# Mask, maximum and copy of the attention scores in one VectorE pass, and a layer loop written out

### What is the reference?

```python
def masked_softmax(logits, mask):
    p = jax.nn.softmax(jnp.where(mask, logits.astype(jnp.float32), NEG_INF), axis=-1)
    return jnp.where(mask, p, 0.0)
...
    def block(args):                      # MLA, blocks of 128 queries
        i, qi = args
        qpos = i * Q_BLOCK + jnp.arange(Q_BLOCK)
        logits = jnp.einsum('bqhd,bkhd->bhqk', qi, k) * scale
        p = masked_softmax(logits, kpos[None, :] <= qpos[:, None])
        return jnp.einsum('bhqk,bkhd->bqhd', p.astype(v.dtype), v)
...
        ps = masked_softmax(ls, tok_mask[:, :, None])     # NSA, selected
        pw = masked_softmax(lw, mw)                       # NSA, window
...
    for l in range(DEPTH):
        ...
        x = x + jnp.concatenate([o_mla, o_nsa], axis=-1) @ w_out[l]
        x = x + conv_ffn(rms_norm(x, ffn_norm[l]), w_up[l], conv_w[l], conv_b[l], w_down[l])
```

### Which lines change?

The mask product on TensorE goes. VectorE makes one pass per head that reads the scores in PSUM and a mask as wide as the scores (zeros, then the triangle), writes minus their sum to SBUF and gives its minimum, which is minus the row maximum. ScalarE takes the exponential in place in SBUF with scale -1. The score banks are released by that pass, and the wait for the `probs` buffer moves from ScalarE to VectorE. The layer loop becomes a Python loop on all five engines, so the instructions stand twice in the program. `kpe_r` moves into a buffer that is free at that time.

```diff
-        ident_b = sb("ident_b", [P, P], BF16)
-        causal = sb("causal", [P, P])
-        causal_b = sb("causal_b", [P, P], BF16)
+        causal = sb("causal", [P, S])
...
-            with act.Fori(0, L) as l:          # also sync, gpsimd, vector, tensor
+            for l in range(L):
...
                 def exps(u):
                     n = (unit(u)[0] + 1) * P
                     act.wait_ge(max_done, at(max_done, l, u + 1))
-                    if u >= 3:
-                        act.wait_ge(t_done, at(t_done, l, u - 2))
-                    sc = score_banks(u)
                     for s in range(2):
-                        last = activate(probs[:, u % 3, s, 0:n], sc[:, s, :], ACT.Exp,
+                        row = probs[:, u % 3, s, 0:n]
+                        last = activate(row, row, ACT.Exp, scale=-1.0,
                                         bias=nmax[:, u % 4, s:s + 1], accum_out=rsum[:, u % 4, s:s + 1])
...
                 def row_max(u):
                     n = (unit(u)[0] + 1) * P
                     dve.wait_ge(sc_done, at(sc_done, l, u + 1))
-                    v.tensor_reduce(nmax[:, u % 4, :], score_banks(u), AX, ALU.max, negate=True)\
-                        .then_inc(max_done, 1)
+                    if u >= 3:
+                        dve.wait_ge(t_done, at(t_done, l, u - 2))
+                    sc = score_banks(u)
+                    for s in range(2):
+                        last = v.tensor_tensor_reduce(probs[:, u % 3, s, 0:n], sc[:, s, :], causal[:, S - n:S], -1.0, -NEG,
+                                                      ALU.add, ALU.min, nmax[:, u % 4, s:s + 1])
+                    last.then_inc(max_done, 1)
...
                 def scores(u):
                     if u >= 2:
-                        pe.wait_ge(exp_done, at(exp_done, l, u - 1))
+                        pe.wait_ge(max_done, at(max_done, l, u - 1))
...
-                        if u < U_MLA or 2 * n > S:
-                            last = mm(sc[:, s, n - P:n], ident_b[:, :], causal_b[:, :], start=False, stop=True)
-                    if u >= U_MLA and 2 * n <= S:
-                        last = mm(sc[:, :, n - P:n], ident_b[:, :],
-                                  causal_b[:, :].unsqueeze(1).broadcast_to([P, 2, P]), start=False, stop=True)
```

More of the change, by code:

```diff
@@ L270, in hybrid_layers @@
         kpe_t = sb("kpe_t", [P, 2, T, ROPE])
-        kpe_r = sb("kpe_r", [P, T, 2, ROPE])
         attn = ExitStack()
@@ L285, in hybrid_layers @@
         ffn.close()
+        kpe_r = pts[1][:, 0, :, 0:2 * ROPE].rearrange("p t (a b) -> p t a b", a=2)
         rows = pts[0][:, 0, :, :].rearrange("p a (b c) -> p (a b) c", c=P)
@@ L442, in _ @@
                 load_x(t)
-            with sp.Fori(0, L) as l:
+            for l in range(L):
                 w_in = a["w_in"][bass.ds(l, 1), :, :].rearrange("o (k p) n -> p (o k) n", p=P)
@@ L587, in rotate @@
                 return tt(v, m0, m1, ALU.add)
-            with pool.Fori(0, L) as l:
+            for l in range(L):
                 ch.layer(l)
@@ L681, in _ @@
             act.dma_start(ident[:, :], a["c_ident"]).then_inc(ident_loaded, 16)
-            for tile, name in consts:
+            act.dma_start(causal[:, S - P:S], a["c_causal"]).then_inc(const_loaded, 16)
+            for tile, name in consts[1:]:
                 act.dma_start(tile[tuple(slice(None) for _ in tile.shape)], a[name]).then_inc(const_loaded, 16)
@@ L702, in _ @@
             act.wait_ge(const_ready, 3)
-            with act.Fori(0, L) as l:
+            for l in range(L):
                 ch.layer(l)
@@ L950, in _ @@
             v.memset(ps[:, :, :], 0.0).then_inc(const_ready, 1)
-            dve.wait_ge(ident_loaded, 16)
-            v.tensor_copy(ident_b[:, :], ident[:, :]).then_inc(const_ready, 1)
+            v.memset(causal[:, 0:S - P], 0.0).then_inc(const_ready, 1)
             def norm_rows(l, w, t, final=False):
@@ L986, in add_x @@
                 tt(xt, xt, ps[:, 2 * t:2 * t + 2, :], ALU.add).then_inc(x_done, 1)
-            with dve.Fori(0, L) as l:
+            for l in range(L):
                 ch.layer(l)
@@ L1021, in _ @@
                 dve.wait_ge(const_loaded, 16 * len(consts))
-                v.tensor_copy(causal_b[:, :], causal[:, :])
                 evac_chunk(0)
@@ L1310, in _ @@
             pe.wait_ge(const_ready, 4)
+            pe.wait_ge(ident_loaded, 16)
             pe.sem_inc(out_acc, CREDIT["out_acc"])
@@ L1320, in norm_transpose @@
                     last.then_inc(tp_done, 1)
-            with pe.Fori(0, L) as l:
+            for l in range(L):
                 def win_first(t):
@@ L1443, in scores @@
                             c = 4 * (pair % 2) + 2 * s
-                            mm3(sc[:, s, :], [qs[:, c, qt], qs[:, c + 1, qt]], [ks[:, c, 0:n], ks[:, c + 1, 0:n]],
-                                True, False)
+                            last = mm3(sc[:, s, :], [qs[:, c, qt], qs[:, c + 1, qt]],
+                                       [ks[:, c, 0:n], ks[:, c + 1, 0:n]], True, True)
                         else:
@@ L1448, in scores @@
                             c = 4 * (h // GROUP) + 2 * branch
-                            first = s == 0 or 2 * n > S
-                            mm(sc[:, s, :], qs[:, h, qt], ks[:, c, 0:n], start=first, stop=False)
-                            mm(sc[:, s, :], qs[:, h, qt], ks[:, c + 1, 0:n], start=False, stop=False)
-                        if u < U_MLA or 2 * n > S:
-                            last = mm(sc[:, s, n - P:n], ident_b[:, :], causal_b[:, :], start=False, stop=True)
-                    if u >= U_MLA and 2 * n <= S:
-                        last = mm(sc[:, :, n - P:n], ident_b[:, :],
-                                  causal_b[:, :].unsqueeze(1).broadcast_to([P, 2, P]), start=False, stop=True)
+                            one_bank = 2 * n <= S
+                            mm(sc[:, s, :], qs[:, h, qt], ks[:, c, 0:n], start=s == 0 or not one_bank, stop=False)
+                            last = mm(sc[:, s, :], qs[:, h, qt], ks[:, c + 1, 0:n], start=False,
+                                      stop=s == 1 or not one_bank)
                     last.then_inc(sc_done, 1)
@@ L1576, in _ @@
                     if s in (U + 1, U + 2):
-                        pe.wait_ge(exp_done, at(exp_done, l, U))
+                        pe.wait_ge(max_done, at(max_done, l, U))
                         pe.wait_ge(lo_done, split(l, POS_WOUT))
```

### What does the profiler show before the change?

How to read it: one execution, slowest core, us unless ns; L and a number is a source line. 1 busy time by engine, 2 the same in 40 slices (tenths; PEclk the granted TensorE clock), 3 DMA queues, 4 the chain that set the end, 5 groups by cost and what they waited for, 6 DMA issues and landing times.

```text
span 1412.0 us, 20009 instructions
## 1 busy us (share of the span) xinstructions
PE 1314.2 (93%) x6754; PEld 1067.9 (76%) x6754; DVE 755.6 (54%) x1200; ACT 648.9 (46%) x1171; POOL 69.7 (5%) x153
## 2 busy tenths in 40 slices
PE   5997888999999999999999978799999999999995
PEld 5995665678888888888889856566888888887884
DVE  6446567735555555533363656775455555564333
ACT  4335466634554544423352545576255445443232
POOL 1013001001000000000000401100000000000000
PEclk9998999999999999999999998999999999999998
DMA  6320100033333333332133110000333333333311
GB/s 205 114 84 1 61 1 1 16 105 80 104 97 89 90 108 100 105 100 94 51 101 95 53 59 2 1 16 16 104 105 89 90 108 99 89 92 117 95 54 59
DMA packets 121493, 107.69 MB, mean 76 GB/s; under 512 B 3875, under 2 KB 110981, under 8 KB 121425
## 3 DMA queue, kind: packets, MB, share of 16 engines
q1 hardware_dynamic: 119200, 102.71, 24.0%
q0 software_dynamic: 1360, 3.45, 0.9%
q10 hardware_dynamic: 864, 0.66, 0.1%
HBM read 104.71 MB, written 2.10 MB: 76 GB/s over the span
## 4 chain that ended last, share of the span: by engine, by line
PE 82%; DVE 8%; issue 5%; ACT 4%; DMA 1%; SPq 0%; DVEq 0%; ACTq 0%
PE ps L1306 24%; PE ps L1308 23%; PE ps L1307 23%; PE ps L1466 3%; PE ps L1501 3%; ACT probs L786 2%; DVE probs L1115 1%; DMA raw<-in_w_in_dram 1%; PE ps L1450 1%; DVE x L986 1%; ACT probs_t L796 1%; PE ps L1451 1%; DVE nmax L1097 1%; PE ps L1490 1%; DVE qf L1073 1%
## 5 line engine op out<-in xcount | busy, mean ns | idle before, releaser
L1306 PE MATMUL ps<-ht_hi,w_hi 128*128 128x512 f32 (+2 forms) x776 | 299.5, 386 | 20.4 <-DVE k_operand L1139 5.3
L1308 PE MATMUL ps<-ht_hi,w_lo 128*128 128x512 f32 (+2 forms) x776 | 298.1, 384 | 0.0
L1307 PE MATMUL ps<-ht_lo,w_hi 128*128 128x512 f32 (+2 forms) x776 | 297.8, 384 | 0.0
L534 DVE TENSOR_TENSOR w_lo<-raw,w_hi 128x1024 fp32r<-128x1024 f32 (+4 forms) x196 | 218.1, 1141 | 104.4 <-ACT w_hi L527 96.3
L527 ACT ACTIVATE w_hi<-raw 128x1024 fp32r<-128x1024 f32 (+4 forms) x196 | 186.5, 982 | 109.1 <-PE ps L1308 103.8
L1251 DVE SCALAR_TENSOR_TENSOR conv<-ps,cols,conv 128x510 f32<-128x510 f32 (+1 forms) x176 | 127.7, 746 | 179.9 <-ACT conv L890 173.8
L1306 PEld LDWEIGHTS ps<-ht_hi,w_hi 128*128 128x128 f32 x776 | 146.7, 189 | 48.9 <-issue 17.5
L1308 PEld LDWEIGHTS ps<-ht_hi,w_lo 128*128 128x128 f32 x776 | 146.8, 189 | 28.1
L1307 PEld LDWEIGHTS ps<-ht_lo,w_hi 128*128 128x128 f32 x776 | 146.7, 189 | 27.0
L1306 PE MATMUL ps<-w_hi,ht_hi 128*128 128x430 f32 (+1 forms) x392 | 147.8, 377 | 5.3 <-DVE ht_lo L973 4.7
L1308 PE MATMUL ps<-w_hi,ht_lo 128*128 128x430 f32 (+1 forms) x392 | 145.4, 371 | 0.0
(11 more groups left out here) (182 smaller groups left out, 1693.5 us busy)
## 6 DMA issues: line engine op xcount, KB each, us to landing
raw<-in_ffn_w_up_dram SPq DMA_DIRECT2D x88, 512.0 KB, 4.5
raw<-in_ffn_w_down_dram SPq DMA_DIRECT2D x44, 512.0 KB, 3.6
raw<-in_w_in_dram SPq DMA_DIRECT2D x32, 430.0 KB, 3.5
raw<-in_w_out_dram SPq DMA_DIRECT2D x16, 512.0 KB, 4.4
raw<-in_nsa_cmp_w_dram SPq DMA_DIRECT2D x8, 512.0 KB, 4.2
x<-in_x_dram SPq DMA_DIRECT2D x4, 512.0 KB, 6.4
out_dram<-probs SPq DMA_DIRECT2D x4, 512.0 KB, 2.6
raw<-in_mla_w_uq_dram SPq DMA_DIRECT2D x4, 384.0 KB, 3.4
```

Source lines behind the costliest of these rows:

```text
L534: last = nc.vector.tensor_tensor(d(w_lo)[:, :, d0:d1], r(raw)[:, :, r0:r1], d(w_hi)[:, :, d0:d1].bitcast(F32), ALU.subtract)
L1306: mm(o, lhs[0], rhs[0], start=start, stop=False)
L1307: mm(o, lhs[0], rhs[1], start=False, stop=False)
L1308: return mm(o, lhs[1], rhs[0], start=False, stop=stop)
```

### How fast was the old version?

| | before |
|---|---|
| median of 3 runs | 1412.97 us (1409.4 to 1413.98) |
| profiled execution, its own time | 1413.73 us |
| its span | 1412.0 us |
| granted TensorE clock, mean | 0.978 |
| busy: PE, DVE, ACT | 1314.2, 755.6, 648.9 us |
| DMA, mean over the span | 76 GB/s |

### Faster or slower?

About level: a run takes 0.17% less time than it did.

| | before | after |
|---|---|---|
| median, 20 runs each | 1413.02 us (1408.78 to 1414.58) | 1411.05 us (1406.08 to 1412.43) |
| ratio of the times | | 0.9983, 95% interval 0.9975 to 0.9991 |
| span of the profiled execution | 1412.0 us | 1410.1 us |
| granted TensorE clock, profiled execution | 0.978 | 0.975 |
| busy: PE, DVE, ACT | 1314.2, 755.6, 648.9 us | 1297.8, 762.8, 654.0 us |

The account below looks back on a forecast made before the run. Attention was taken as bounded by TensorE late, with VectorE nearly as loaded in the mixed part. The terms summed to 2 x (-4 - 2 + 3 - 1.5) = -9 us, or 1404; the forecast was 1405 us, range 1392 to 1421.

Parts of the forecast that it names:

- mask products out: Attention: 80 mask products removed per layer, 0.08 us each, 6 us a layer, about 4 of it on the path.
- score banks released earlier: Attention: scores no longer wait for the exponentials of unit u-2, a gain of 2 us a layer.
- two passes on VectorE: Attention: passes and accumulator reads add 0.3 to 0.55 us a unit, mostly hidden late; 3 us a layer charged in mixed part.
- loop written out: Layer loop: register targets become constants and the jump goes, a gain of 1.5 us a layer.
- Late attention is near TensorE's limit: Late attention: TensorE comes closest to the limit, PE busy 8.76 of 9.79 us per four NSA units.
- the prediction's strongest way to a slower kernel: VectorE becomes the pacer: 53 us of added DVE work, half on the path against 13 us of savings, about 1426 us.
- ScalarE about the same: Attention: ScalarE's work stays about the same, with no term in the sum.

Follow-up runs that it names:

- the late release: Kernel after, with TensorE again waiting for the exponentials of unit u-2, not its VectorE pass, before writing the score banks: 1404.92 us, ratio to before 0.9958.

### Why the prediction missed

The prediction's sum gave 9 us faster, its forecast 8, and the kernel is 2 us faster. The main cause of the small outcome is that leaving TensorE's mask products out takes about 10 us off at an equal granted clock (7.4 as measured, 1405.45 against 1412.83 us), and most of it is given back in two ways: the VectorE passes that take the products' place, with the exponentials that now read SBUF, cost 2 to 4 us, and the kernel after runs at a lower granted clock, 0.9761 against 0.9811, which goes with 2.5 to 5 us.

Times at equal clock, below, are mean times carried to a clock of 0.980 by 0.74 us for each 0.001, the slope within 102 runs of all kernels. The slopes of single kernels run from 0.50 to 1.04, so such differences are good to 1 or 2 us.

| step of the sum | forecast, us | at equal clock, us |
|---|---|---|
| mask products out | -8 | -9.9 |
| score banks released earlier | -4 | +0.4 |
| two passes on VectorE | +6 | +3.5 |
| ScalarE | 0 | +0.4 |
| loop written out | -3 | -0.6 |
| sum | -9 | -6.2 |
| granted clock, 0.9811 to 0.9761 | 0 | +3.7 |

**The steps that failed: the earlier release of the score banks, 4 us of gain, and the granted clock, put at nothing.** The release was to save the scores' wait for the exponentials of unit u-2. In late attention, at full clock, it brought 0.4 us a layer. With the release put back to its old place and all else changed, the kernel took 1404.92 us (7 runs), less than with the early release (1411.05). At an equal clock the two are 0.4 us apart; the rest goes with the clock, 0.9811 against 0.9761.

The clock is the other half. The page of the kernel before showed it beforehand: its first MLA stretch was granted 0.86 of the clock, so part of attention was already at 1.2 GHz, and the sum had no term for a change that alters TensorE's work there. That time follows the clock was tested by giving TensorE redundant work: 224 redundant transposes ahead of its waits brought the clock to 0.9895 and the time to 1407.43 us, below the kernel after without them. With products that add zeros in the place of the mask products, the clock was 0.9802 and the time 1414.47 us.

Why the clock is lower in the kernel after stays open. More work on TensorE raised it in these two runs, and leaving the mask products out of the kernel before came with 0.9775 (4 runs). But with the late release the same products are gone and the clock is 0.9811, and with the late release and the exponentials read from PSUM it is 0.9775 again (8 runs). Neither the amount of work nor the release alone accounts for all of them; by which pattern of work the clock falls isn't shown.

**The mask products, 8 us of gain on the path.** This step was about right. 160 products went out, for 7.4 us as measured and 10 at equal clock. On the chain of waits of the kernel before they had 8.5 us.

**Late attention is near TensorE's limit: half right.** PE was busy 8.76 of 9.79 us there, but the chain that ends last runs in turn through ScalarE, VectorE and TensorE. With the products alone left out, 2.7 us of TensorE's busy time went from a stretch of 49.3 us at full clock, and the stretch shrank by 1.1 us; with the whole change it shrank by 0.8. The 0.3 us between are the passes (+0.3), exponentials that read SBUF (+0.4) and the early release (-0.4). Over both layers this stretch gives 1.5 us; the larger part of the 6 us at equal clock lies in the earlier stretches, where the clock varies and one trace of each kernel can't divide it. Attention takes about 190 us of a layer, where the prediction had 165.

**The two VectorE passes, 6 us of loss: mis-sized.** The cost was taken as 0.3 to 0.55 us a unit. The pieces were about right (the accumulator read takes 83 ns, and passes and reads add up to 0.24 us a unit more than the reductions), but they overlap: the next pass starts with the read. The trace shows 1.31 us from start to end against 1.225 for the reduction at 512 keys, so 0.09. The price in time was 2.9 us at equal clock between two kernels without mask products, one with the reduction and one with the passes; the latter also has the loop written out, which saved 0.6, so the passes alone are nearer 3.5. Between two kernels that both have the products and the loop written out, one adding the mask and one adding zeros behind the whole change, the passes, the slower exponentials and the early release together cost only 2.2 us, so 3.5 is the upper end. VectorE didn't become the pacer, the prediction's strongest way to a slower kernel: it was busy 34.9 of 48.5 us in late attention. (By the prediction's own terms the savings on that way are 15 us, not 13, and its 1426 lay outside its own range.) The Trainium skill, "VectorE: DVE Perf Modes", section "Two Vector instructions with no wait between them", says that an operation that also gives out its accumulator is two instructions; the trace agrees, with 192 passes and 192 reads.

**ScalarE about the same: small miss.** An exponential from SBUF takes 15 to 30 ns more than from PSUM (711 against 684 ns at 512 columns), and its accumulator read 16 ns less (189 against 205); it costs 0.4 us more in the late stretch. The Trainium skill, same page, section "The TRN2 errata — SBUF-src ops pay a fixed extra latency per instruction", gives ScalarE 224 cycles of fixed cost from SBUF and 172 from PSUM; the sign agrees. At 1.2 GHz, the clock that the page gives ScalarE, 52 cycles would be an estimated 43 ns; the measured difference is smaller.

**The loop written out, 3 us of gain: mis-sized.** Alone it brought 1 us (0.9989), 0.6 at equal clock.

The range (1392 to 1421) held the time, but the chance of 0.58 for faster by over 0.3% leaned on a sum with 4 us of gain from a release that gave none and no term for a clock that took about as much.

### What carries over to other kernels?

Where the granted clock of a stretch is below 1, a change there can move the clock, and the clock can move the time as much as the change itself. Read the clock of the stretch before pricing such a change, and compare kernels at an equal clock before explaining a difference of a few microseconds. An engine busy 90% of a stretch need not pace it: follow the chain of waits through one period, and price each engine's pieces of it. On VectorE the second of two passes started 0.62 us after the first, which was 0.69 us long; so take start-to-end times of a pair, not the sum of the lengths.

### What was not expected of the hardware?

In a run with 224 redundant 128x128 transposes on TensorE the granted clock was higher than without them, 0.9895 against 0.9761 in the mean of a whole execution and 0.98 against 0.88 in the first MLA stretch. The Trainium skill, "TensorE: Matmul & The Clock Gate", Part 4, says that full clock "doesn't engage for transpose-mode"; the two differ, and here the measurement decides, with the reserve that the run also swapped the order of two waits.

Executions of one kernel differ with the clock too: the kernel after took 1406.08 us in its run at clock 0.980 and 1412.43 us in one at 0.974.
